# A two-layer hybrid trunk on one core: two scratch round trips issued one weight tile earlier, and eight more dummy matmuls

## The chip, the cores and the metric

The kernel runs on one core of one Trainium2 chip. The metric is the device time in microseconds of one execution. TensorE has two clock levels, 1.2 and 2.4 GHz; the profile gives the granted share of the higher one.

## The reference, cut to what matters

Two layers over 512 positions of width 1024. Each layer normalises x, projects it, runs four head groups of 256 columns, gates each with a SiLU path, projects the result back and adds it to x.

```python
def hybrid_layer(x, ...):
    h = rmsnorm(x, norm_w)
    proj = h @ w_in                          # 1024 x 4160
    p_rwkv, p_conv, p_moba, p_ret = jnp.split(proj, ...)
    y_rwkv = rwkv7_time_mix(p_rwkv...) * silu(gate)
    y_conv = short_conv_mix(p_conv...) * silu(gate)
    y_moba = moba_attention(p_moba...) * silu(gate)
    y_ret  = retention_chunkwise(p_ret...) * silu(gate)
    return x + concat(y_rwkv, y_conv, y_moba, y_ret) @ w_out
```

The RWKV-7 group is a recurrence over time, `state = state * w_t - (state kk_t) (kk_t a_t)^T + v_t k_t^T`. The kernel does it in chunks of 64 positions, and each chunk needs the inverse of a unit lower triangular 64x64 matrix per head, 32 matrices in all.

## The kernel before

Five engines run programs of their own and meet at semaphores. The activations stand transposed in `act_hi` and `act_lo` (a high part and the remainder), and `w_in` is read in 33 tiles of 128 columns (`TILES`), `w_out` in 8 (`OUT_SLOTS`); 41 per layer. A tile is a 1024x128 block of 512 KB, and its product with the activations takes 24 matmuls of 512 columns on TensorE: high by high (L711), low by high (L713), high by low (L714). The first two tiles, `k0` and `k1`, go in halves (L750 to L752).

A weight tile i takes four steps. SP loads it into one of two raw slots, `w_raw[:, i % 2]` (`load_weights`, L512), once tile i-2 has left that slot. ScalarE copies it rounded into one of four `w_hi` slots (`weight_high`, L1168), once TensorE is done with tile i-4; for the tiles `mv0`, `mv1`, `moba_g0` and `moba_g1` GpSimd does this instead (L656). GpSimd then writes the remainder to `w_lo` (L661) and counts up `w_split`, which both TensorE and SP's load of tile i+2 wait for. `weight_high` stands in ScalarE's program right behind the read of the projection four tiles before: that of `mq1` behind `rv1`, that of `mk0` behind `ret_g0`, that of `mk1` behind `ret_g1`. Each engine does its steps in the order of its program, and a step that waits holds what is behind it.

The order of steps is written out in `layer_steps`. The part that matters: scores 3, `rv1`, `to_rows kap` and `bet`, `block_rows 0`, `ret_g0`, `to_rows rv` and `alp`, `block_rows 1`, `ret_g1`, `to_rows rk`, `block_rows 2`, and then the tiles `mq0`, `mq1`, `mk0`, `mk1`, `mv0`, ... in quarters, with small steps between them. Behind the second quarter of `mq0` stands `retain_state` (L1033 on TensorE), which waits until ScalarE has copied both banks of `to_rows rk` (L1262); `retain_scores 0` (L1044) follows.

The inverses of 16x16 blocks are found by VectorE with one block per partition (`block_rows`, L1583 and L1584). To bring the blocks there and back, SP makes two round trips through DRAM. `blocks_out` waits for the scores' last read by VectorE (L1569), writes `a_scratch` with two DMAs, waits for them, and loads `A_blk`. `inverses_back` waits for `blocks_done` (the last L1584) and `blocks_turned` (L1590), writes `t_scratch` and `tt_scratch`, and reads each back with four DMAs. TensorE uses what came back in `inverse_x`, in the middle of `mk0`. All of these DMAs stand in the same queue of SP as the weight loads (L512), between them.

At the start TensorE makes the norm row (L692), turns two blocks of rows (L685), and does six dummy products of the identity with itself (L697) into the bank that `k0` then overwrites. Each dummy is two records in the trace.

Of the kernel before, what the change touches and what calls it, by code (L numbers as in the profile page):

```python
# [59 lines left out]
for _base, _names in ((RWKV, ("r", "k", "v")), (CONV, ("cb", "cc", "ch", "conv_g")),  # L60
                      (MOBA, ("mq", "mk", "mv", "moba_g")), (RET, ("rq", "rk", "rv", "ret_g"))):
    for _i, _n in enumerate(_names):
        for _p in range(2):
            TILE_COLS[f"{_n}{_p}"] = _base + G * _i + P * _p
TILES = ["k0", "k1", "wa", "r0", "r1", "v0", "v1", "rwkv_g0", "rwkv_g1",
# [246 lines left out]
def trunk_kernel(nc, x, norm_w, w_in, w_out, rwkv_mu, rwkv_w0, rwkv_w2, rwkv_a0, rwkv_a2, rwkv_k_k,  # L312
# [25 lines left out]
    with ExitStack() as ctx:  # L338
# [84 lines left out]
        def s(name):  # L423
            if name not in sem:
                sem[name] = ctx.enter_context(nc.semaphore(name))
            return sem[name]
# [16 lines left out]
        def at(name, layer, n=None):  # L443

            return s(name), layer * SIGNALS[name] + (SIGNALS[name] if n is None else n)

        def full(job, layer):
            b, nf, _, _ = locate(job, layer)
            return bank_full[b], nf + 1

        def read(job, layer, n=None):

            b, _, nr, readers = locate(job, layer)
            return bank_read[b], nr + (readers if n is None else n)
# [32 lines left out]
        def _(sp):  # L487
            def load(dst, src, name):
                sp.dma_start(dst, src).then_inc(s(name), 16)
# [7 lines left out]
            def load_weights(i):  # L497

                layer, j = divmod(i, n_stream)
                if i >= 2 + RAW:  # L500
                    sp.wait_ge(s("w_split"), i - RAW + 1)
                n = 2 * LORA if STREAM[j] == "wa" else P
                if j < len(TILES):
                    c = TILE_COLS[TILES[j]]
                    dst, src = w_raw[:, i % RAW, :, 0:n], w_in[layer, :, c:c + n]
                else:

                    a, pair = divmod(j - len(TILES), 4)
                    k = Y_ORDER[2 * pair]
                    dst = w_raw[:, i % RAW].rearrange("p k c -> p (k c)").rearrange("p (j c) -> p j c", j=2)  # L510
                    src = w_out[layer, k * P:(k + 2) * P, a * T:(a + 1) * T]
                sp.dma_start(dst, src.rearrange("(k p) c -> p k c", p=P)).then_inc(s(f"w_loaded{i % RAW}"), 16)  # L512
# [42 lines left out]
            def clear_inverses():  # L555

                sp.wait_ge(s("zeros"), 1)
                for scratch in (t_scratch, tt_scratch):
                    load(scratch.rearrange("m x -> (m x)").rearrange("(q y) -> q y", q=P), zeros, "cleared")

            def blocks_out(layer):

                sp.wait_ge(*read("scores311", layer))
                for c in range(2):
                    load(chunk_rows(a_scratch, c, 0, MATS), SC[head_rows(c), :, 128:192], "a_out")
                sp.wait_ge(s("a_out"), 32 * (layer + 1))
                load(A_blk, blocks_of(a_scratch), "blocks_in")

            def inverses_back(layer):

                sp.wait_ge(*at("blocks_done", layer))
                sp.wait_ge(s("cleared"), 32)
                load(blocks_of(t_scratch), T_blk, "t_out")
                sp.wait_ge(*at("blocks_turned", layer))
                load(blocks_of(tt_scratch), TT_blk, "tt_out")
                sp.wait_ge(s("t_out"), 16 * (layer + 1))
                for image in range(2):
                    for r in range(2):
                        load(Ti[head_rows(r), image], chunk_rows(t_scratch, r, 2 * HEADS * (image ^ r), 2 * HEADS), "t_back")
                sp.wait_ge(s("tt_out"), 16 * (layer + 1))  # L580
                for image in range(2):
                    for r in range(2):
                        load(TiT[head_rows(r), image], chunk_rows(tt_scratch, image, 2 * HEADS * (image ^ r), 2 * HEADS), "tt_back")

            def skew_bias():

                sp.wait_ge(s("bias_rows"), 1)


                load(bias_scratch.rearrange("h q c -> q h c")[:, :, 0:DIST], bias_rows, "bias_out")  # L590
                sp.wait_ge(s("bias_out"), 16)
                skewed = bias_scratch.rearrange("h q c -> h (q c)")[:, 0:P * DIST].rearrange("h (q c) -> q h c", c=DIST)
                load(bias[:, :, :], skewed[:, :, P - 1:P - 1 + T], "bias_back")

            i = 2 + RAW
            for layer in range(DEPTH):
                while i < (layer + 1) * n_stream:
                    j = i - layer * n_stream
                    if j == len(TILES) + 4:
                        sp.wait_ge(*full("moba_y1", layer))  # L600
                        weight = norm_w[layer + 1] if layer < DEPTH - 1 else final_norm_w
                        load(norm_next, weight.partition_broadcast(P), "next_loaded")
                        for n, t in enumerate(ROW_ORDER):

                            sp.wait_ge(*at("y_split", layer, 2 * n + 2))
                            if layer > 0:
                                sp.wait_ge(s("x_spill"), 16 * NT * layer)
                            load(x_rows[:, t, :], x_scratch[t] if layer > 0 else x[0, t * P:(t + 1) * P, :], f"x_back{t}")
                    if i == 9:
                        skew_bias()  # L610
                    if i == 12:
                        clear_inverses()
                    if j == TILES.index("mk0"):
                        blocks_out(layer)
                    if j == TILES.index("mv0"):
                        inverses_back(layer)
                    if j == TILES.index("mq0"):
                        sp.wait_ge(*full("rows_v1", layer))
                        for p in range(2):
                            sp.wait_ge(*read(f"bonus{p}", layer))  # L620
                        load(eps_page, ret_eps, "ret_eps")
                    load_weights(i)
                    i += 1
                if layer < DEPTH - 1:
                    for k in range(3):
                        load_weights(i)
                        i += 1
                    for t in range(NT):
                        sp.wait_ge(*read(f"o1_{t}", layer))
                        load(x_scratch[t], x_rows[:, t, :], "x_spill")  # L630
# [35 lines left out]
        def _(pe):  # L666
            mm = pe.matmul

            def begin(job, layer):
                b, nf, nr, _ = locate(job, layer)  # L670
                if nr > 0:
                    pe.wait_ge(bank_read[b], nr)
                return bank[b]
# [19 lines left out]
            turn(0, 0)  # L693
            turn(1, 0)
            b = begin("k0", 0)
            for _ in range(6):
                mm(b[:, 0:P], ident, ident, start=True, stop=True)  # L697

            for layer in range(DEPTH):
# [201 lines left out]
                def attend_turn(u):  # L901
                    first, n = unit_first(u), len(unit_blocks(u))
                    for hh in range(2):
                        pe.wait_ge(*at("prob_norm", layer, first + (hh + 1) * n))
                        b = begin(f"pt{u}_{hh}", layer)
                        for _, c0, w in unit_blocks(u):
                            for c in range(c0, c0 + w, P):
                                ins = pe.transpose(b[:, c:c + P], PB[:, hh, c:c + P], ident)  # L908
                        end(ins, f"pt{u}_{hh}", layer)
# [224 lines left out]
        def _(act):  # L1134
# [35 lines left out]
            for layer in range(DEPTH):  # L1170
# [110 lines left out]
                def attend_turn(u):  # L1281
                    w = sum(w for _, _, w in unit_blocks(u))
                    for hh in range(2):
                        act.wait_ge(*full(f"pt{u}_{hh}", layer))
                        go(PT[:, hh, 0:w], ps(f"pt{u}_{hh}", layer)[:, 0:w], ACT.Copy).then_inc(done(f"pt{u}_{hh}", layer), 1)
# [632 lines left out]
```

## Time and profile before

| | |
|---|---|
| median of 3 runs | 606.26 us (605.69 to 607.01) |
| the profiled execution: time, span | 607.01 us, 605.0 us |
| TensorE busy | 592.1 us, 98% of the span |
| VectorE, ScalarE, GpSimd busy | 371.6, 268.2, 248.1 us |
| DMA, mean | 107 GB/s |

The profiled execution is the slowest of the three, 0.75 us over the median, and 2.0 us of its time lie outside its span. In a busy row of TensorE a 512-column matmul stands with some 390 ns, but such matmuls start 227 ns apart: they overlap, so a full row of tenths does not say how dense the work is, and the starts do.

### The profile page before, as it was taken

The numbers are of one execution on the slowest core, as the hardware profiler recorded it, in microseconds if no ns is written. First come the engines' busy times: TensorE is split into PE (matmuls) and PEld (weight loads), VectorE is DVE, ScalarE is ACT, GpSimd is POOL, SyncE is SP. The second block draws the span as 40 slices with busy tenths as digits, with TensorE's granted clock in tenths as the row PEclk, the third lists the DMA queues.
The fourth block names the chain that finished last, engine by engine and source line by source line (L and its number), as shares of the span: only waits on it lengthen the run. The fifth ranks groups of instructions, "written<-read, shape, count | busy, mean of one in ns | idle before, by whom it ended". The sixth has DMA issues, their size and how long they took to land.

```text
span 605.0 us, 12039 instructions
## 1 busy us (share of the span) xinstructions
PE 592.1 (98%) x4946; PEld 477.2 (79%) x4946; DVE 371.6 (61%) x634; ACT 268.2 (44%) x534; POOL 248.1 (41%) x194
## 2 busy tenths in 40 slices
PE   7999999999999999999999999999999999999996
PEld 5977878887877777878898788888787777787884
DVE  5867976561358467782543797937233783779273
ACT  6284332423145456342766542233323535646153
POOL 5764553315713132444535455333184222236250
PEclk9999999999999999999999999999999999999998
DMA  9456534426222121255534433450633121223423
GB/s 283 148 146 195 182 89 115 103 43 151 72 73 71 36 70 38 71 174 172 157 112 135 105 85 94 126 125 5 153 98 79 38 70 37 70 65 121 164 69 139
DMA packets 103210, 64.69 MB, mean 107 GB/s; under 512 B 28992, under 2 KB 94068, under 8 KB 103029
## 3 DMA queue, kind: packets, MB, share of 16 engines
q1 hardware_dynamic: 103156, 63.93, 37.6%
q8 instruction: 39, 0.64, 0.4%
q14 instruction: 15, 0.11, 0.1%
HBM read 55.78 MB, written 8.14 MB: 106 GB/s over the span
## 4 chain that ended last, share of the span: by engine, by line
PE 92%; DVE 3%; DMA 1%; ACT 1%; issue 1%; POOL 1%; SPq 0%; DVEq 0%; ACTq 0%; POOLq 0%
PE bank L711 19%; PE bank L714 18%; PE bank L713 17%; PE bank L1094 5%; PE bank L1096 5%; PE bank L1095 5%; PE bank L827 2%; PE bank L897 2%; PE bank L924 2%; PE bank L908 2%; PE bank L685 1%; PE bank L882 1%; DVE pages L1460 1%; DVE pages L1503 1%; PE bank L842 1%; PE bank L750 1%
## 5 line engine op out<-in xcount | busy, mean ns | idle before, releaser
L661 POOL TENSOR_TENSOR w_lo<-w_raw,w_hi 128x512 fp32r<-128x512 f32 x156 | 214.4, 1395 | 282.9 <-ACT w_hi L1168 279.0
L711 PE MATMUL bank<-act_hi,w_hi 128*128 128x512 f32 x496 | 201.1, 406 | 1.0 <-DVE pages L1489 1.0
L714 PE MATMUL bank<-act_lo,w_hi 128*128 128x512 f32 x496 | 193.8, 391 | 0.0
L713 PE MATMUL bank<-act_hi,w_lo 128*128 128x512 f32 x480 | 187.4, 390 | 0.0
L711 PEld LDWEIGHTS bank<-act_hi,w_hi 128*128 128x128 f32 x496 | 93.1, 188 | 30.8 <-issue 11.8
L714 PEld LDWEIGHTS bank<-act_lo,w_hi 128*128 128x128 f32 x496 | 93.1, 188 | 20.0
L713 PEld LDWEIGHTS bank<-act_hi,w_lo 128*128 128x128 f32 x480 | 90.3, 188 | 16.4
L1168 ACT ACTIVATE w_hi<-w_raw 128x512 fp32r<-128x512 f32 x140 | 79.6, 620 | 49.7 <-DMA w_raw<-in_w_out_dram 30.0
L1246 ACT ACTIVATE pages<-bank 128x512 f32<-128x512 f32 x24 | 14.3, 597 | 87.5 <-PE bank L714 87.5
L1094 PE MATMUL bank<-w_hi,act_hi 128*128 128x512 f32 x128 | 50.1, 392 | 1.3 <-issue 1.3
L1096 PE MATMUL bank<-w_hi,act_lo 128*128 128x512 f32 x128 | 49.9, 389 | 0.0
L1095 PE MATMUL bank<-w_lo,act_hi 128*128 128x512 f32 x128 | 49.8, 389 | 0.0
L656 POOL TENSOR_TENSOR w_hi<-w_raw,constants 128x512 fp32r<-128x512 f32 (+1 forms) x20 | 20.9, 1044 | 37.4 <-DMA w_raw<-in_w_in_dram 32.8
L1799 DVE TENSOR_TENSOR x_or_y<-x_or_y,bank 128x512 f32<-128x512 f32 x16 | 10.9, 687 | 37.2 <-PE bank L1096 37.2
L1094 PEld LDWEIGHTS bank<-w_hi,act_hi 128*128 128x128 f32 x128 | 24.0, 188 | 6.9 <-issue 2.0
L1096 PEld LDWEIGHTS bank<-w_hi,act_lo 128*128 128x128 f32 x128 | 24.0, 188 | 5.0
L1095 PEld LDWEIGHTS bank<-w_lo,act_hi 128*128 128x128 f32 x128 | 24.0, 188 | 4.9
L1279 ACT ACTIVATE pages<-pages,small 128x128 f32<-128x128 f32 (+3 forms) x32 | 17.8, 558 | 17.8 <-DVE small L1632 17.7
L1229 ACT ACTIVATE x_or_y<-bank 128x512 f32<-128x512 f32 x16 | 9.6, 598 | 36.4 <-PE bank L714 36.4
L1627 DVE SCALAR_TENSOR_TENSOR pages<-bank,bias 128x128 f32<-128x128 f32 (+3 forms) x32 | 14.8, 485 | 14.9 <-PE bank L897 14.9
L1562 DVE SCALAR_TENSOR_TENSOR x_or_y<-x_or_y,bank 128x512 f32<-128x512 f32 x16 | 10.9, 683 | 13.8 <-ACT x_or_y L1229 13.8
L1489 DVE SCALAR_TENSOR_TENSOR pages<-bank,params,pages 128x511 f32<-128x511 f32 x12 | 8.9, 746 | 16.1 <-ACT pages L1183 16.1
(196 smaller groups left out, 894.3 us busy)
## 6 DMA issues: line engine op xcount, KB each, us to landing
w_raw<-in_w_in_dram SPq DMA_DIRECT2D x62, 512.0 KB, 4.0
w_raw<-in_w_out_dram SPq DMA_DIRECT2D x16, 512.0 KB, 3.8
pages<-in_x_dram SPq DMA_DIRECT2D x4, 512.0 KB, 6.0
x_or_y<-in_x_dram SPq DMA_DIRECT2D x4, 512.0 KB, 3.7
x_scratch<-x_or_y SPq DMA_DIRECT2D x4, 512.0 KB, 3.7
x_or_y<-x_scratch SPq DMA_DIRECT2D x4, 512.0 KB, 3.2
out_dram<-pages SPq DMA_DIRECT2D x8, 256.0 KB, 2.2
bias_scratch<-pages SPq DMA_DIRECT2D x1, 1280.0 KB, 7.4
```

The lines of the kernel that those rows point to most:

```text
L656: pool.tensor_tensor(w_hi[:, i % HI, k, 0:n], raw, const("one").unsqueeze(2).to_broadcast([P, H, n]), ALU.mult).then_inc(s("w_high_pool"), 1)
L661: ins = pool.tensor_tensor(low, raw, w_hi[:, i % HI, k, 0:n].bitcast(F32), ALU.subtract)
L711: mm(b[:, :], hi, act_hi[:, k, :], start=n == 0, stop=False)
L713: mm(b[:, :], lo, act_hi[:, k, :], start=False, stop=False)
L714: ins = mm(b[:, :], hi, act_lo[:, k, :], start=False, stop=n == KT - 1)
L1094: mm(b[:, :], act_hi[:, k, tc], hi[:, wc], start=first, stop=False)
L1095: mm(b[:, :], act_hi[:, k, tc], lo[:, wc], start=False, stop=False)
L1096: ins = mm(b[:, :], act_lo[:, k, tc], hi[:, wc], start=False, stop=last)
L1168: go(w_hi[:, i % HI, k, 0:n], w_raw[:, i % RAW, k, 0:n], ACT.Copy).then_inc(s("w_high"), 1)
L1246: go(dst, ps(job, layer)[:, :], ACT.Copy).then_inc(done(job, layer), 1)
L1279: go(pb, pb, ACT.Exp, bias=row_max[:, n:n + 1], accum_out=row_sum[:, n:n + 1]).then_inc(s("prob"), 1)
L1627: ins = stt(PB[:, hh, c0:c0 + w], ps(job, layer)[:, c0:c0 + w], 0.125, bias[:, 2 * p + hh, T - w:T], ALU.mult, ALU.add)
```

## The change

In SP's program `blocks_out` moves from ahead of the load of `mk0` to ahead of the load of `mq1`, and `inverses_back` from ahead of the load of `mv0` to ahead of the load of `mk1`, in both layers. The dummy products at the start go from 6 to 14.

```diff
@@ -610,9 +610,9 @@
                         skew_bias()
                     if i == 12:
                         clear_inverses()
-                    if j == TILES.index("mk0"):
+                    if j == TILES.index("mq1"):
                         blocks_out(layer)
-                    if j == TILES.index("mv0"):
+                    if j == TILES.index("mk1"):
                         inverses_back(layer)
                     if j == TILES.index("mq0"):
                         sp.wait_ge(*full("rows_v1", layer))
@@ -693,7 +693,7 @@
             turn(0, 0)
             turn(1, 0)
             b = begin("k0", 0)
-            for _ in range(6):
+            for _ in range(14):
                 mm(b[:, 0:P], ident, ident, start=True, stop=True)
```

SP's queue in the first layer, before. The pairs of loads (`w_raw`) are `mq0` and `mq1`, then `mk0` and `mk1`; the last row starts with `mv0`.

```order
L512 DMA w_raw<-in_w_in_dram 128x8x128 [waits w_split] x2
L489 DMA a_scratch<-pages 64x16x64 [waits bank3_read]
L489 DMA a_scratch<-pages 64x16x64
L489 DMA pages<-a_scratch 128x16x16 [waits a_out]
L512 DMA w_raw<-in_w_in_dram 128x8x128 [waits w_split] x2
L489 DMA t_scratch<-pages 128x16x16 [waits cleared,blocks_done]
L489 DMA tt_scratch<-pages 128x16x16 [waits blocks_turned]
L489 DMA pages<-t_scratch 64x8x64 [waits t_out]
L489 DMA pages<-t_scratch 64x8x64 x3
L489 DMA pages<-tt_scratch 64x8x64 [waits tt_out]
L489 DMA pages<-tt_scratch 64x8x64 x3
L512 DMA w_raw<-in_w_in_dram 128x8x128 [waits w_split] x12
```

The same stretch of SP's queue after the change:

```order
L512 DMA w_raw<-in_w_in_dram 128x8x128 [waits w_split]
L489 DMA a_scratch<-pages 64x16x64 [waits bank3_read]
L489 DMA a_scratch<-pages 64x16x64
L489 DMA pages<-a_scratch 128x16x16 [waits a_out]
L512 DMA w_raw<-in_w_in_dram 128x8x128 [waits w_split] x2
L489 DMA t_scratch<-pages 128x16x16 [waits cleared,blocks_done]
L489 DMA tt_scratch<-pages 128x16x16 [waits blocks_turned]
L489 DMA pages<-t_scratch 64x8x64 [waits t_out]
L489 DMA pages<-t_scratch 64x8x64 x3
L489 DMA pages<-tt_scratch 64x8x64 [waits tt_out]
L489 DMA pages<-tt_scratch 64x8x64 x3
L512 DMA w_raw<-in_w_in_dram 128x8x128 [waits w_split] x13
```

The load of `mq1` now stands behind the first round trip, in one pair with `mk0`, and the load of `mk1` behind the second, ahead of that of `mv0`.

ScalarE's program is the same in both kernels. Here are its rows from the copy of `ret_g1`'s bank on; the L1168 rows are the rounding of `mk1`, the L1262 rows the copies of `to_rows rk`, L1331 belongs to `retain_state`, and L1246 reads `mq0`:

```order
L1229 ACTIVATE x_or_y<-bank 128x512 [waits bank1_full]
L1168 ACTIVATE w_hi<-w_raw 128x512 [waits w_loaded0,bank1_full]
L1168 ACTIVATE w_hi<-w_raw 128x512
L1262 ACTIVATE pages<-bank 128x4x128 [waits bank6_full]
L1262 ACTIVATE pages<-bank 128x4x128 [waits bank7_full]
L1331 ACTIVATE pages<-bank 128x384 [waits rotated,bank4_full,const_b]
L1246 ACTIVATE pages<-bank 128x512 [waits bank3_full,bank0_full]
```

The landing of `mk1` (`w_loaded0`) is what the first L1168 waits for, and the four rows below stand behind it.

TensorE's program changes at the start alone:

```order
 L692 MATMUL bank<-pages,constants 128x512 x2
 L685 MATMUL bank<-constants,pages 128x128 x16
-L697 MATMUL bank<-constants 128x128 x6
+L697 MATMUL bank<-constants 128x128 x14
 L750 MATMUL bank<-act_hi,w_hi 128x256
 L751 MATMUL bank<-act_hi,w_lo 128x256
```

The eight more dummies stand ahead of the first matmul of `k0`.

## Rows read from the trace of the kernel before

**Rows 1.** The page: the chain that ended last, by engine.

```profile
PE 92%; DVE 3%; DMA 1%; ACT 1%; issue 1%; POOL 1%; SPq 0%; DVEq 0%; ACTq 0%; POOLq 0%
```

**Rows 2.** Waits of TensorE: total us, times, longest us.

```profile
PE bank L711 <- DVE pages L1489: 1.0, 1, 1.0
```

**Rows 3.** Timeline, TensorE and GpSimd at the start: start us, us, engine, line.

```profile
7.93 3.67 PE L685 MATMUL bank<-constants,pages 128*128 128x128 f32 x16 [1.29 <-DVE pages L1454]
...
11.39 2.70 PE L697 MATMUL bank<-constants 128*128 128x128 f32 x12
...
11.69 1.28 POOL L661 TENSOR_TENSOR w_lo<-pages,w_hi 128x512 fp32r<-128x512 f32 x1
...
13.81 0.40 PE L750 MATMUL bank<-act_hi,w_hi 128*128 128x256 f32 x1
...
15.36 1.03 PE L685 MATMUL bank<-constants,pages 128*128 128x128 f32 x8
```

**Rows 4.** Waits of SP's queue.

```profile
SPq L489 <- DVE pages L1584: 33.6, 2, 16.8
...
SPq L489 <- DVE pages L1569: 11.0, 2, 5.5
```

**Rows 5.** Timeline, SP's queue, first layer.

```profile
103.77 1.40 SPq L489 DMA_DIRECT2D a_scratch<-pages  x2
108.42 0.37 SPq L489 DMA_DIRECT2D pages<-a_scratch  x1
108.83 3.84 SPq L512 DMA_DIRECT2D w_raw<-in_w_in_dram  x2
129.54 0.37 SPq L489 DMA_DIRECT2D t_scratch<-pages  x1
...
138.04 1.25 SPq L512 DMA_DIRECT2D w_raw<-in_w_in_dram  x2
```

**Rows 6.** Timeline, VectorE: first and last row of the block inverses, first layer.

```profile
111.38 0.27 DVE L1579 MEMSET pages<- 128x256 f32 x1 [7.64 <-DMA pages<-a_scratch]
...
129.13 0.39 DVE L1584 TENSOR_REDUCE pages<-pages 128x15 f32<-128x225 f32 x1
```

**Rows 7.** Timeline, GpSimd: rounding of `mv0`, first and second layer.

```profile
143.18 1.04 POOL L656 TENSOR_TENSOR w_hi<-w_raw,constants 128x512 fp32r<-128x512 f32 x1 [16.30 <-DMA w_raw<-in_w_in_dram]
...
435.85 1.04 POOL L656 TENSOR_TENSOR w_hi<-w_raw,constants 128x512 fp32r<-128x512 f32 x1 [16.47 <-DMA w_raw<-in_w_in_dram]
```

**Rows 8.** Timeline, ScalarE: rounding of `mk1`, copies of `to_rows rk`, both layers.

```profile
123.40 1.14 ACT L1168 ACTIVATE w_hi<-w_raw 128x512 fp32r<-128x512 f32 x2
124.45 1.07 ACT L1262 ACTIVATE pages<-bank 128x512 f32<-128x512 f32 x2
...
415.90 1.14 ACT L1168 ACTIVATE w_hi<-w_raw 128x512 fp32r<-128x512 f32 x2
416.94 1.07 ACT L1262 ACTIVATE pages<-bank 128x512 f32<-128x512 f32 x2
```

**Rows 9.** Timeline, TensorE: `retain_state`, first and second layer.

```profile
126.41 1.08 PE L1033 MATMUL bank<-pages 128*64 128x64 f32 x24
...
418.90 1.08 PE L1033 MATMUL bank<-pages 128*64 128x64 f32 x24
```

**Rows 10.** Timeline, ScalarE: `mq1` rounded behind `rv1`, then `ret_g0`.

```profile
108.98 1.14 ACT L1168 ACTIVATE w_hi<-w_raw 128x512 fp32r<-128x512 f32 x2
110.02 2.05 ACT L1262 ACTIVATE pages<-bank 128x512 f32<-128x512 f32 x4
115.69 0.60 ACT L1229 ACTIVATE x_or_y<-bank 128x512 f32<-128x512 f32 x1 [3.62 <-PE bank L714]
```

**Rows 11.** Timeline, SP's queue, second layer: `mv0` and `mv1`.

```profile
430.51 1.32 SPq L512 DMA_DIRECT2D w_raw<-in_w_in_dram  x2
```

**Rows 12.** Two stretches at the end: length, busy by engine, PEclk, DMA share, GB/s.

```profile
599.00:601.00 2.00, 0.01 (x1) 0.00 (x0) 0.89 (x3) 1.13 (x4) 0.00 (x0) 1.00 0.51 193
601.00:605.00 4.00, 0.00 (x0) 0.00 (x0) 0.77 (x2) 0.72 (x1) 0.00 (x0) 0.50 0.44 166
```

## The prediction, made before the changed kernel was run

> **What bounds the kernel now.** I read the chain that ended last first: TensorE holds 92% of it [rows 1]. The waits of TensorE come next, because a busy share can hide gaps. Behind the start they hold one real stall, 1.0 us ahead of the projection of v1 [rows 2]; everywhere else the matmuls stand close. So TensorE's own stream sets the time, any pause put into it is paid in full, and a change to SP's queue can only win what TensorE now waits for on SP. That is nothing: no row of TensorE waits for a block that came back or for a weight tile in the middle of a layer.
>
> Then SP's own waits, to see whether its queue makes the blocks late. It doesn't: SP stands at the first round trip for 5.5 us per layer until VectorE has read the scores (L1569), and at the second for 16.8 us until VectorE has done the block inverses (L1584) [rows 4]. SP is early at both. To reach either wait one load sooner makes neither signal come sooner.
>
> **The two moves in SP's queue.** Removed and added is nothing; two round trips pass one load each, so two loads per layer become late. I take the times of before and ask who is waiting for these loads.
>
> *The load of mq1 behind blocks_out.* The scores are read at 103.77 us, A_blk is issued at 108.42, and the next load at 108.83 [rows 5]. There mq1's load will now stand, in one pair with mk0's. What a pair does is seen at mv0 and mv1: issued from 138.04 on, the first was usable at 143.18 [rows 5, 7], 5.1 us later. So mq1 lands at about 114.0. ScalarE wants it at 108.98 [rows 10] and will stand there for 5.0 us; behind it are the 2.05 us of copies for kap and bet and the read of ret_g0 at 115.69 [rows 10]. They end at 114.0 + 1.04 + 2.05 = 117.1, so the read of ret_g0 is 1.4 us late. TensorE needs the banks of kap for the transposes of alp, behind the eight of rv; eight take 1.03 us [rows 3], so that is about 115.7 + 0.7 = 116.4, and the kap copies, the first half of the 2.05, are over at 114.0 + 1.04 + 1.03 = 116.1. The next projection goes into the other bank. I take **0 us** for this move; what covers it is ScalarE's idle 3.62 us ahead of the read of ret_g0 [rows 10]. If the cover is gone (a landing over 0.3 us later than the pair shows), it costs the excess, 0 to 2 us per layer. Below nothing it can't go, as nothing of TensorE's waits is removed.
>
> *The load of mk1 behind inverses_back.* This is the large one. Before, mk1 was the second load of the pair at 108.83 [rows 5], and ScalarE rounded it at 123.40 [rows 8] without a wait. Now its load stands behind the wait for VectorE's last block row, which ends at 129.13 + 0.39 = 129.5 [rows 6], and behind the ten DMAs of the round trip, the first at 129.54. It takes the place in which mv0's load stood, 138.04 [rows 5]. It will be usable when mv0 was: at 143.18 [rows 7]. Block rows are not held by this (ScalarE's read of ret_g1, for which VectorE waits, stands ahead of the rounding), so the 129.5 holds, and nothing locks.
>
> Queued behind the rounding on ScalarE are the two copies of to_rows rk, L1262. They started 1.05 us behind the rounding and took 1.07 [rows 8]. They now end at 143.18 + 1.05 + 1.07 = 145.3. TensorE's retain_state waits for both and stood at 126.41 [rows 9]. With 0.15 us for the hand-over it starts at 145.45: **19.0 us** in which TensorE does nothing, as its program is in order and the quarters of mq0 that could fill the gap stand behind retain_state.
>
> The second layer has the same pattern: mv0's load at 430.51 [rows 11], usable at 435.85 [rows 7], so the copies end at 437.97 and retain_state starts at 438.1 instead of 418.90 [rows 9]: **19.2 us**.
>
> Nothing gives these back. The work that follows is TensorE's stream again; the blocks are back before it resumes. The next loads, mv0 right behind mk1 and mv1 behind mk1's split, come with TensorE 19 us further back relative to them, so mv0's rounding on GpSimd, which takes some 5 us with the remainder, gets more room.
>
> **What the pause does to the clock.** The last matmul is over at 599.0; from 599 to 601 us the granted clock is 1.00, from 601 on 0.50, the 1.2 GHz level [rows 12]. So 2.0 us of idleness were enough there, and a pause of 19 us will end at 1.2 GHz. How long TensorE stays there is seen only at the start. The column of the granted clock doesn't show the lower level there, but the spacing does: 16 transposes from 7.93 to 11.39 are 0.216 us apart, and 8 like them from 15.36 on stand 0.11 apart [rows 3]. The rise lies at about 13.8, in the last dummy. Counted from the first transpose that is 5.9 us of work at half speed, counted from the first dummy 2.5 us [rows 3]. Half of that time is lost: 1.2 to 3.0 us per pause. I take 2.5, near the upper end, because the work behind the pause begins with small matmuls and transposes as the start did: **5.0 us** for both, bounds 0 (if the first work behind it isn't bound by TensorE) and 7.
>
> **The eight more dummies.** The sixth ends where k0 starts, 13.81 [rows 3]. What k0 waits for, the split of its first tile, is done at 11.69 + 1.28 = 12.97 [rows 3], so the dummies already fill 0.8 us more than the wait, and the eight new ones lie wholly on the path: 16 records. At 2.4 GHz a 128-column record takes the 0.11 us of the later transposes: 1.75 us. At 1.2 GHz it takes the (13.81 - 11.39) / 12 = 0.20 us of the six: 3.2 us. As nothing ahead of the rise changes, I take the first, less 0.1 us because the split of k1 is no longer waited for: **1.65 us**. The third and fourth turns come later by this too, and VectorE's long chain to the stall of [rows 2] with them, so the 1.0 us of this stall stays; if it were absorbed, 1.0 would go. The gain side is nothing: the full clock is there when k0 starts.
>
> The Trainium skill, "TensorE: Matmul & The Clock Gate", Part 1: The HAM clock gate, says that the moment of the rise varies from run to run of one kernel. By that the rise could come behind k0's start in some runs, and there more dummies would take the time at half speed instead of useful work; the trace has one start only, in which the rise lies at the end of the six. By the page's reading the sum would be some 1.5 us higher in such a run, and it is no gain in any.
>
> **The sum.** Against the profiled execution's 607.0: 1.65 + 19.0 + 19.2 + 5.0 = 44.9 us, so 651.9. The median of the runs lies 0.75 us lower: 651.1. I put the forecast between them, at **651.5 us**, 7.5% over 606.26.
>
> **The rivals.**
>
> *The clock costs little.* The pauses are there, but what follows them is bound by hand-overs between engines, or the clock rises soon. For it: retain_state and the first scores behind the pause are small matmuls, whose copies TensorE may have to wait for anyway. Against it: the 512-column matmuls of mq0 stand right behind them. Time: 651.5 - 5.0 = 646.5, with 1.2 us each 649.
>
> *The first move stalls too.* If mq1 lands later than 114.3, by the contention of the pair with A_blk, the kap copies come behind TensorE's transposes in both layers, and the clock may stay. For it: A_blk and two loads are in flight within 1 us. Against it: A_blk is small. Time: 2 to 3 us per layer, 656 to 657.
>
> *No slower than before.* ScalarE has idle time, and a rounding that waits costs nothing as long as its copies end before retain_state needs them. They ended at 124.45 + 1.07 = 125.5 [rows 8], 0.9 us ahead of 126.41. So the point from which it decides is a landing of mk1 by 124.3; then the time is 607 + 1.6, or 606.5 if the dummies too are hidden. For it: 92% on TensorE, and all steps of ScalarE hidden so far. Against it: the landing is the end of the block inverses plus 13.6 us, so they would have to be over at 110.7, and VectorE only gets their input at 111.38 [rows 6].
>
> *The change brings the blocks sooner and a little time is won.* It needs SP to be late at its waits, and TensorE to wait for the blocks. Both are against the rows [rows 4, 2]. Time: at best 606.26 - 1 us.
>
> **How the numbers follow.** Forecast 651.5 as described, from 649.5 to 654: 0.62. Clock costs little, 645 to 649.5: 0.16. First move stalls too or the clock stays low longer, 654 to 659: 0.14. Other mechanisms, slower still or pauses partly filled: 0.05. No slower: 0.02; faster 0.01. The range is 645.5 to 657.5 and leaves out about 0.15. A measurement of this kernel can tell about 0.2%, 1.2 us, from no change. Slower by more than that: 0.97; within it 0.02; faster 0.01.
>
> **What would show it.** Right: in SP's queue the first load behind the eight reads of t and tt is followed by ScalarE's L1168, not GpSimd's L656; ScalarE's L1168 heads its waits with "DMA w_raw<-in_w_in_dram", some 50 us in four (19.8 and 19.9 for mk1, 5 each for mq1); TensorE has a wait of 19 us ahead of L1033 for L1262, twice; the granted clock is 0.50 from some 2 us into each pause until 2 to 6 us behind it; 28 records of L697 where 12 were, and k0 starts at 15.5. SP's wait for L1584 is about the same length per layer. Wrong: a TensorE without a pause at L1033 (then ScalarE was not held, or something else filled in), a pause of another length (then the landing is misjudged), or a pause at the transposes of alp (then the first move costs as well).

## The result and the profile after

The changed kernel takes 647.25 us in the median of 4 runs (646.94 to 647.59), the kernel before 606.51 beside it. The ratio is 1.0673, with a 95% interval of 1.0655 to 1.0692: 6.7% slower, 40.7 us. The profiled execution took 648.27 us with a span of 646.3, 41.3 more than the span before.

The waits of TensorE after the change answer to [rows 2] (total us, times, longest us):

```profile
PE bank L1033 <- ACT pages L1262: 34.3, 2, 17.3
...
PE bank L989 <- issue: 1.2, 1, 1.2
PE bank L908 <- issue: 0.6, 1, 0.6
PE bank L711 <- DVE pages L1489: 0.4, 1, 0.4
```

The first row is new and nearly the whole loss: two pauses at `retain_state`, which wait for ScalarE's copies of `to_rows rk`. The two rows put down to issue are new too and were in no step of the prediction. The stall ahead of v1's projection is 0.4 us where it was 1.0. That size belongs to the single execution as much as to the kernel: e1 below, whose start is that of the kernel before, has no such stall at all.

SP's queue around the second round trip, first layer, against [rows 5]:

```profile
109.25 1.69 SPq L512 DMA_DIRECT2D w_raw<-in_w_in_dram  x2
...
128.19 0.37 SPq L489 DMA_DIRECT2D t_scratch<-pages  x1
...
136.66 1.38 SPq L512 DMA_DIRECT2D w_raw<-in_w_in_dram  x2
```

ScalarE's timeline, against [rows 8] and [rows 10]:

```profile
114.50 1.15 ACT L1168 ACTIVATE w_hi<-w_raw 128x512 fp32r<-128x512 f32 x2 [5.01 <-DMA w_raw<-in_w_in_dram]
115.55 2.04 ACT L1262 ACTIVATE pages<-bank 128x512 f32<-128x512 f32 x4
117.46 0.62 ACT L1229 ACTIVATE x_or_y<-bank 128x512 f32<-128x512 f32 x1
...
123.32 0.60 ACT L1229 ACTIVATE x_or_y<-bank 128x512 f32<-128x512 f32 x1 [2.86 <-PE bank L714]
141.85 1.15 ACT L1168 ACTIVATE w_hi<-w_raw 128x512 fp32r<-128x512 f32 x2 [17.94 <-DMA w_raw<-in_w_in_dram]
142.91 1.06 ACT L1262 ACTIVATE pages<-bank 128x512 f32<-128x512 f32 x2
```

And TensorE's on both sides of the pause, against [rows 9], then of the second layer's:

```profile
126.50 0.39 PE L714 MATMUL bank<-act_lo,w_hi 128*128 128x512 f32 x1
144.23 1.79 PE L1033 MATMUL bank<-pages 128*64 128x64 f32 x24 [17.34 <-ACT pages L1262]
145.95 2.08 PE L1044 MATMUL bank<-pages 64*128 64x128 f32 x16
```

ScalarE reads ret_g1's bank at 123.32, has nothing it may do for 17.94 us because mk1 has not landed, and the two copies that TensorE waits for come right behind the rounding. At 144.23 TensorE goes on. Its 24 small matmuls take 1.79 us where they took 1.08.

The stretches of the pause show the clock (length, busy of PE, PEld, DVE, ACT, POOL, then PEclk, DMA share, GB/s):

```profile
126.80:132.10 5.30, 0.09 (x1) 0.00 (x0) 1.66 (x4) 0.00 (x0) 0.00 (x0) 1.00 0.43 49
132.10:144.20 12.10, 0.00 (x0) 0.00 (x1) 0.00 (x0) 2.12 (x4) 1.57 (x2) 0.50 0.75 173
144.20:149.10 4.90, 4.87 (x43) 4.37 (x44) 1.62 (x4) 0.49 (x1) 0.92 (x1) 0.50 0.41 107
149.20:154.00 4.80, 4.80 (x22) 3.82 (x21) 2.50 (x3) 0.60 (x1) 2.28 (x2) 1.00 0.00 0
```

The full clock stays for 5.2 us of idleness, from 126.9 to 132.1, then it is 1.2 GHz until 4.9 us behind the resumption. In the second layer the two are 5.0 and 5.1 us.

The 41.3 us can be split by the starts of TensorE's matmuls. From the first matmul of mq0 to that of mq1 it took 7.9 us in each layer before (123.50 to 131.37, 416.00 to 423.86), and 27.5 and 27.2 after (123.91 to 151.40, 438.12 to 465.33).

| part | us |
|---|---|
| up to the first matmul of mq0 | 0.4 |
| the two pauses | 34.5 |
| the low clock behind them: `retain_state` to mq1's first matmul takes 7.17 and 7.23, and 4.96 before | 4.5 |
| elsewhere, about the size of the two waits on issue | 1.9 |

The first row compares single executions. The traced one of the kernel before holds the stall of 1.0 us; against e1's trace, which has the same start and no stall, the changed kernel reaches mq0 1.5 us later (123.91 against 122.41).

### The profile page after: what moved, and what is told of

It is laid out like the page before. It is cut to its first block, busy times and chain, and to the rows that moved or that the text cites. A ratio compares the mean times of both kernels' runs of the same rounds, so it can differ in the third digit from the quotient of the medians.

```text
span 646.3 us, 12071 instructions
## 1 busy us (share of the span) xinstructions
PE 597.9 (93%) x4962; PEld 482.2 (75%) x4962; DVE 369.7 (57%) x634; ACT 268.7 (42%) x534; POOL 246.8 (38%) x194
## 4 chain that ended last, share of the span: by engine, by line
PE 73%; DMA 1%; issue 1%; SPq 1%; DVE 1%; ACT 1%; ACTq 0%; DVEq 0%
PE bank L711 15%; PE bank L714 13%; PE bank L713 13%; PE bank L1094 5%; PE bank L1095 4%; PE bank L1096 4%; PE bank L897 2%; PE bank L924 2%; PE bank L908 2%; PE bank L882 1%; PE bank L827 1%; PE bank L1044 1%; SPq L489 1%; DMA w_raw<-in_w_in_dram 1%; PE bank L1009 1%
## 5 line engine op out<-in xcount | busy, mean ns | idle before, releaser
L661 POOL TENSOR_TENSOR w_lo<-w_raw,w_hi 128x512 fp32r<-128x512 f32 x156 | 212.8, 1384 | 320.6 <-ACT w_hi L1168 319.2
L1168 ACT ACTIVATE w_hi<-w_raw 128x512 fp32r<-128x512 f32 x140 | 79.7, 621 | 93.6 <-DMA w_raw<-in_w_in_dram 51.8
L1246 ACT ACTIVATE pages<-bank 128x512 f32<-128x512 f32 x24 | 14.3, 597 | 92.0 <-PE bank L714 92.0
L1094 PE MATMUL bank<-w_hi,act_hi 128*128 128x512 f32 x128 | 50.2, 392 | 1.3 <-issue 1.3
L1033 PE MATMUL bank<-pages 128*64 128x64 f32 x48 | 3.6, 317 | 34.3 <-ACT pages L1262 34.3
L1033 PEld LDWEIGHTS bank<-pages 128*64 128x64 f32 x48 | 3.3, 222 | 35.1 <-issue 35.1
L1094 PEld LDWEIGHTS bank<-w_hi,act_hi 128*128 128x128 f32 x128 | 24.0, 188 | 6.9 <-issue 2.0
```

Source lines behind the costliest of these rows:

```text
L661: ins = pool.tensor_tensor(low, raw, w_hi[:, i % HI, k, 0:n].bitcast(F32), ALU.subtract)
L1094: mm(b[:, :], act_hi[:, k, tc], hi[:, wc], start=first, stop=False)
L1168: go(w_hi[:, i % HI, k, 0:n], w_raw[:, i % RAW, k, 0:n], ACT.Copy).then_inc(s("w_high"), 1)
L1246: go(dst, ps(job, layer)[:, :], ACT.Copy).then_inc(done(job, layer), 1)
```

## The experiments

### Which edit does it

**e1**, the kernel before with one line changed:

```diff
-                    if j == TILES.index("mv0"):
+                    if j == TILES.index("mk1"):
                         inverses_back(layer)
```

> The kernel before with the second round trip alone moved one load earlier. Theory (ScalarE stands at the rounding of mk1, and the copies of to_rows rk stand behind it): two pauses of TensorE of about 17.4 us ahead of L1033, each followed by some 5 us at 1.2 GHz that costs 2.2 us; 39 us in all, so 645 to 647 us. Rival (the three edits only cost together, for instance as mq1's late load pushes ScalarE first): clearly under 640 us.

Measured: 644.65 us, ratio 1.0635 (1.0619 to 1.0652), 38.9 us slower. Its waits of TensorE:

```profile
PE bank L1033 <- ACT pages L1262: 34.2, 2, 17.1
```

The loss is that of this one line, all but 2 us. The rival, that the edits only cost together, falls.

This trace also shows VectorE's block products (L1583) without GpSimd's remainder of mk1 beside them, which matters below:

```profile
123.12 0.40 DVE L1583 TENSOR_TENSOR pages<-pages 128x144 f32<-128x144 f32 x1
```

**e2**, the kernel before with the other:

```diff
-                    if j == TILES.index("mk0"):
+                    if j == TILES.index("mq1"):
                         blocks_out(layer)
```

> The kernel before with the first round trip alone moved one load earlier. Theory: ScalarE waits 5.0 us at the rounding of mq1 in each layer, the read of ret_g0 comes 1.8 us late, and TensorE doesn't notice: within 0.2% of before, no wait of TensorE at L827. Rival (the margin at the transposes of alp is gone): 1 to 4 us slower, with a gap in TensorE behind the projection of ret_g0.

Measured: 606.11 us against 605.80, ratio 1.0005 (0.9995 to 1.0015). ScalarE does stand at the rounding of mq1, and its next read comes late. In the first layer TensorE's transposes of rv and alp (L827) stand close to what is ahead and behind, 1.66 us from the first transpose to the next projection as before. In the second layer, the last two rows, it is 1.86 us where it was 1.67 before, so the cover is 0.2 us too short there:

```profile
114.23 1.15 ACT L1168 ACTIVATE w_hi<-w_raw 128x512 fp32r<-128x512 f32 x2 [4.84 <-DMA w_raw<-in_w_in_dram]
...
117.19 0.62 ACT L1229 ACTIVATE x_or_y<-bank 128x512 f32<-128x512 f32 x1
```

```profile
115.57 0.39 PE L714 MATMUL bank<-act_lo,w_hi 128*128 128x512 f32 x1
115.80 1.91 PE L827 MATMUL bank<-constants,pages 128*128 128x128 f32 x16
117.46 0.48 PE L711 MATMUL bank<-act_hi,w_hi 128*128 128x512 f32 x1
...
408.24 2.10 PE L827 MATMUL bank<-constants,pages 128*128 128x128 f32 x16
410.10 0.47 PE L711 MATMUL bank<-act_hi,w_hi 128*128 128x512 f32 x1
```

Two waits of ScalarE of one origin, a load passed by a round trip: 4.8 us cost next to nothing, 17.9 us (in the changed kernel) cost 17.3. The first fits, just, into ScalarE's idle time.

### Why a late load stops TensorE

**e4**, the changed kernel, with the load of mk1 as late as before but its rounding on GpSimd:

```diff
-POOL_HIGH = ("mv0", "mv1", "moba_g0", "moba_g1")
+POOL_HIGH = ("mk1", "mv0", "mv1", "moba_g0", "moba_g1")
```

> The changed kernel, with the rounding of mk1 given to GpSimd as that of mv0 is, so that ScalarE has nothing to wait for while the load is just as late. Theory (the cost is what stands behind the rounding on ScalarE, not the late load): GpSimd waits some 18 us for mk1's landing at 141.8, is done with it by 147, TensorE wants mk1 at about 151.8; no pause at L1033, the clock stays, 606.5 to 608 us. Rival (the late tile itself is what TensorE lacks): a pause ahead of mk1's or mv0's matmuls, 620 us or more.

Measured: 608.69 us, ratio 1.0039 (1.0025 to 1.0053); the forecast said 608 at the most. 38 us are gone although mk1 lands at the same point of SP's queue. GpSimd's timeline:

```profile
143.07 1.04 POOL L656 TENSOR_TENSOR w_hi<-w_raw,constants 128x512 fp32r<-128x512 f32 x1 [21.27 <-DMA w_raw<-in_w_in_dram]
```

and TensorE has no wait at L1033. So TensorE never lacked the tile; what it lacked were ScalarE's copies behind the rounding. The 2.4 us (by the ratio; 2.9 by the medians) that stay over the kernel before are the size of the dummies alone (e3, below). This version has the two moves of the change and costs no more than the dummies; it is also no faster than before, as nothing waited for the blocks.

**e5**, the changed kernel, with the rounding behind the copies on ScalarE:

```diff
                     go(XY[:, k, :], ps(job, layer)[:, :], ACT.Tanh, scale=0.5).then_inc(done(job, layer), 1)
-                    weight_high(job, layer)
+                    if job != "ret_g1":
+                        weight_high(job, layer)
...
                            go(rows[what][:, :, p * P:(p + 1) * P], src.rearrange("p (t c) -> p t c", t=NT), ACT.Copy).then_inc(done(job, layer), 1)
+                    if what == "rk":
+                        weight_high("ret_g1", layer)
```

> The changed kernel, with ScalarE's rounding of mk1 put behind the two copies of to_rows rk instead of ahead of them. Theory (order on ScalarE): retain_state starts at once at about 126.8, but its result's copy L1331 now stands behind the rounding, so the pause moves to retain_values (L1060), which waits for the state and which TensorE reaches some 7.8 us later; the pause shrinks from 17.4 to about 10 us per layer, 631 to 634 us. Rival (the late tile itself holds TensorE): no change, 647 us.

Measured: 636.20 us, ratio 1.0497 (1.0483 to 1.0511), above the 631 to 634 expected. The wait moved as expected:

```profile
PE bank L1060 <- DVE pages L1748: 23.3, 2, 11.7
```

```profile
133.65 0.39 PE L714 MATMUL bank<-act_lo,w_hi 128*128 128x512 f32 x1
145.76 1.55 PE L1060 MATMUL bank<-pages 128*64 128x128 f32 x12 [11.73 <-DVE pages L1748]
```

Each pause is 5.4 to 5.6 us shorter than in the changed kernel, and the total 10.7 us less by the two ratios. I had reckoned with 7.4 us each: ScalarE's copy of the state is followed by VectorE's prefix and its masking of the scores before TensorE may go on, and I had left that chain out. The rival (no change) falls. The load is as late as in the changed kernel: its price depends also on which step stands behind it.

### What the clock takes

**e6**, the changed kernel with the pause filled:

```diff
                     b = begin("ret_state", layer)
+                    for _ in range(74):
+                        mm(b[:, 0:P], ident, ident, start=True, stop=True)
+                    for q in range(2):
+                        pe.wait_ge(*read(f"rows_rv{q}", layer))
+                        pe.wait_ge(*read(f"rows_rk{q}", layer))
```

> The changed kernel with 74 dummy products of 0.22 us ahead of TensorE's wait for to_rows rk, 16.5 us that fit into the pause of 17.4. Theory (the pause drops the clock to 1.2 GHz, and 2.2 us are lost behind each): the copies of rk end when they did, the granted clock stays at 1.00 and mq0's end comes 2.2 us sooner in each layer, 642 to 643.5 us. Rival (what follows the pause is slow through hand-overs between engines, the clock doesn't matter): no change, 647 us.

Measured: 645.32 us, ratio 1.0646 (1.0631 to 1.0660), 1.6 us less than the changed kernel by the two ratios where 4 to 5 were expected. The clock did stay (granted 1.00 from 126 to 143.5 us), but the waits put down to issue grew:

```profile
PE bank L990 <- issue: 0.9, 1, 0.9
PE bank L989 <- issue: 0.8, 1, 0.8
PE bank L993 <- issue: 0.6, 1, 0.6
```

2.3 us in three places instead of 1.8 in two. That explains half a microsecond of the missing 3, no more. e9 fills the pause with fewer instructions.

**e9**, the same with wide dummies:

```diff
                     b = begin("ret_state", layer)
+                    for _ in range(19):
+                        mm(b[:, :], ident, const("cos"), start=True, stop=True)
+                    for q in range(2):
+                        pe.wait_ge(*read(f"rows_rv{q}", layer))
+                        pe.wait_ge(*read(f"rows_rk{q}", layer))
```

> The changed kernel with the pause filled by 19 wide products (512 columns, some 0.86 us each, 16.3 us) in place of 74 small ones: 36 instead of 148 more records per layer in TensorE's program. Theory (the clock costs 2.4 us per pause, and the small ones gave part of it back through gaps where TensorE waits for its next instructions): granted clock 1.00 through both pauses, 642.5 to 644 us, and fewer such gaps than with 74. Rival (a held clock is worth less than 2 us in all): 645 to 647 us.

Measured: 642.62 us, ratio 1.0608 (1.0593 to 1.0624): 3.9 us less than the changed kernel by the ratios. The pause and what follows:

```profile
125.75 16.48 PE L1028 MATMUL bank<-constants 128*128 128x512 f32 x38
142.68 1.05 PE L1035 MATMUL bank<-pages 128*64 128x64 f32 x24 [0.45 <-ACT pages L1264]
143.66 1.16 PE L1046 MATMUL bank<-pages 64*128 64x128 f32 x16
```

```profile
126.80:144.00 17.20, 16.75 (x66) 7.70 (x67) 0.76 (x2) 2.30 (x5) 2.49 (x2) 1.00 0.63 137
```

The `retain_state` matmuls take 1.05 us again, not 1.79, and from there to mq1's first matmul it is 4.92 us (142.68 to 147.60), not 7.17; in e6 it is 4.93 (143.88 to 148.81). So the low clock behind the pauses costs about 4 us, in agreement with 4.5 from the segments, and the rival (under 2 us) falls. The waits on issue stand in two places where e6 had three, as expected, but their sum is no smaller, 2.4 us. Both runs give the clock back alike; why the whole of e6 saves less than that of e9 stays open.

### What the dummies cost

**e3**, the kernel before with `range(14)` for `range(6)` at L696:

> The kernel before with 14 dummies in place of 6. Forecast of the prediction: 1.65 us slower. What the changed kernel's trace suggests: k0 starts 1.3 us later, but the stall of TensorE ahead of v1's projection (1.0 us) shrinks by 0.6, so 0.4 to 1.0 us slower.

Measured: 608.50 us, ratio 1.0040 (1.0026 to 1.0053): 2.4 to 2.7 us, above the 0.4 to 1.0 expected and above the prediction's 1.65. k0 starts 2.1 us later than in the trace of before, but the first matmul of mq0 only 0.5 (124.02 against 123.50). The stall of 1.0 us ahead of v1 is in the trace of before and not in this one. That isn't shown to be the dummies' doing: e1 has six dummies and no stall, and against its trace mq0 comes 1.6 us later (122.41). Behind mq0 stand these waits:

```profile
PE bank L989 <- issue: 0.9, 1, 0.9
PE bank L908 <- issue: 0.9, 1, 0.9
```

```profile
178.81 0.33 PE L990 MATMUL bank<-pages 64*64 64x64 f32 x4
180.08 0.28 PE L989 MATMUL bank<-pages 64*64 64x64 f32 x2 [0.94 <-issue]
```

In the middle of a dense row of 64-column matmuls, 160 us behind the dummies, TensorE stands for a microsecond with nothing to wait for. The profile's row on instruction transfers reads 39 packets before and 40 with the dummies:

```profile
q8 instruction: 40, 0.66, 0.5%
```

**e10** and **e11** ask whether the mere number of instructions does that. To the kernel before:

```diff
                 mm(b[:, 0:P], ident, ident, start=True, stop=True)
+            for _ in range(8):
+                mm(b[0:32, 0:1], ident[:, 0:32], ident[:, 0:1], start=True, stop=True)
```

with 24 in place of 8 in e11.

> The kernel before with 8 more dummies as in e3, but tiny ones (32x32 weights, one column), so that TensorE's program has as many more instructions and next to no more work. Theory (16 more records shift where TensorE's program is refilled into the dense stretches of 64-column matmuls): gaps of some 1 us at L989 and L908 put down to issue as in e3, 1.5 to 2.2 us slower than before. Rival (the gaps come from the time at which k0 starts or from the dummies' work): no such gaps, within 0.5 us of before.

Measured: 607.19 us, ratio 1.0024 (1.0014 to 1.0034). The 16 new records take 0.67 us at the start and k0 begins 0.1 us later than before, yet:

```profile
PE bank L991 <- issue: 1.2, 1, 1.2
PE bank L910 <- issue: 0.3, 1, 0.3
```

L991 and L910 are L989 and L908, moved by two lines. The waits stand where e3's do, 1.5 us together, and the time is 1.4 us over the kernel before, just under the 1.5 to 2.2 expected.

> The same with 24 tiny dummies, as many instructions as e8 has. Theory (the place of the refill): the gaps of e8, at L989, L990 and L993, return, 2 to 3.5 us slower than before. Rival: within 0.5 to 1 us of before.

Measured: 609.71 us, ratio 1.0059 (1.0047 to 1.0070), 3.6 us for 24 tiny ones, just above the 2 to 3.5 expected. Its waits on issue are 2.3 us together, the longest of them:

```profile
PE bank L991 <- issue: 1.1, 1, 1.1
PE bank L992 <- issue: 0.7, 1, 0.7
```

The rivals don't hold: in e10 the dummies do next to no work and k0 starts 0.1 us later, and the waits are there.

**e8**, 30 dummies of full size:

> The kernel before with 30 dummies. 24 more than six are 48 records of 0.112 us, 5.4 us at 2.4 GHz. The stall ahead of v1 can absorb 0.6 us at the most, as VectorE's chain to it is pushed by the later turns: 4.5 to 5.5 us slower. Rival (the slack at the start is larger, since much of the first 50 us isn't bound by TensorE): under 3 us slower.

Measured: 613.53 us, ratio 1.0124 (1.0111 to 1.0138), 7.5 us, above the range expected. Its waits on issue, at L989, L990 and L993, are 2.8 us together, and the first matmul of mq0 starts 2.9 us later than before.

**e7**, no dummy at all:

> The kernel before without any dummy. k0's first tile is split at 13.0 us, so k0 starts 0.8 us sooner than before. If the clock rises at 12.6 to 13.9 as in the two traces at hand, whatever TensorE does: 0.3 to 0.8 us faster or the same. If the rise needs the dummies' work: k0 runs at 1.2 GHz for 2 to 3 us more, 1 to 1.5 us slower than the first case, so 0 to 1 us slower than before.

Measured: 606.61 us against 606.23, ratio 1.0004 (0.9993 to 1.0015). Without them the clock doesn't hold. Three stretches of its start:

```profile
11.10:14.50 3.40, 1.37 (x12) 1.18 (x10) 2.53 (x5) 3.14 (x8) 3.24 (x4) 1.00 1.15 263
14.50:17.90 3.40, 3.40 (x19) 3.40 (x18) 2.80 (x6) 1.34 (x3) 3.32 (x3) 0.50 0.92 298
17.90:25.00 7.10, 7.10 (x60) 6.93 (x60) 5.12 (x9) 1.37 (x4) 6.79 (x9) 1.00 0.47 134
```

TensorE idles 2.0 us for the split of k0's tile, and from 14.5 to 17.9 us, busy all the time, it runs at 1.2 GHz. The first tiles come up to 0.9 us later, and yet no loss can be told in the time. In this trace there is no stall ahead of v1; that the stall took the delay up is argued and not shown, as e1 has none either. The six dummies buy a full clock from which this kernel gains nothing that can be measured, and cost nothing either.

### A try at the stall ahead of v1

**e12**, the kernel before, with the derived parameters ahead of the bias rows on VectorE:

```diff
-            for bucket, start, stop in bucket_runs():
-                ins = dve.tensor_copy(...)
-            ins.then_inc(s("bias_rows"), 1)
             for l in range(DEPTH):
                 dve.wait_ge(*read(f"params{l}", -1))
...
+            for bucket, start, stop in bucket_runs():
+                ins = dve.tensor_copy(...)
+            ins.then_inc(s("bias_rows"), 1)
```

> The kernel before, with VectorE making the derived parameters ahead of the 7 us of bias row copies instead of behind them, a try at the 1.0 us stall of TensorE ahead of v1's projection. ScalarE's first reads and the weight stream come 5 us sooner, but VectorE's own chain to the stall starts 1.4 us later. If the stream of weights and ScalarE hold the stall: up to 1 us faster. If VectorE's chain does: 0 to 1.5 us slower.

Measured: 607.19 us, ratio 1.0018 (1.0009 to 1.0027), 1.1 us slower. There is no stall ahead of v1 in this trace. One of the same kind stands ahead of r0's projection, from 31.8 to 33.1 us, and is longer:

```profile
PE bank L711 <- DVE pages L1489: 1.4, 1, 1.4
```

It is VectorE's chain that TensorE waits for there too, in line with the second of the two cases expected. No version tried here is faster than the kernel before.

## Why the prediction was right, and where its terms missed

It said 651.5 us, with a range of 645.5 to 657.5; the measured 647.25 lies in it, 4 us below the likeliest value. It doesn't lie in the band of 649.5 to 654, which had 0.62, but in that of the rival "clock costs little", which had 0.16 and which the traces refute: the time alone would have pointed to the wrong cause. By its own steps:

*What bounds the kernel, and that SP is early at both waits*: held. With SP free sooner it waited for the same signals, L1569 now 8.0 us at the longest (5.5 before) and L1584 17.2 (16.8).

*The move of blocks_out costs 0*: held but for 0.2 us, e2. The read of ret_g0 came at 117.46, 1.4 us behind where the dummies alone would have put it, as reckoned. The reckoned margin of 0.3 us rests on a sum that doesn't come out (eight transposes in 1.03 us, then 0.7 us for them), and in the second layer it wasn't there: from the first transpose to the next projection TensorE took 1.87 us in the changed kernel (429.88 to 431.75) and 1.67 before. The rival in which this move stalls for 2 to 3 us per layer falls.

*The move of inverses_back stops ScalarE at the rounding of mk1, and TensorE at retain_state*: held in place, in number and in what releases it; e1, e4 and e5 show the cause. **The size was off**: 19.0 and 19.2 us were forecast, 17.3 and 17.0 measured. The step that failed is "the 129.5 holds". The block rows of VectorE ended sooner, so SP wrote `t_scratch` at 128.19 and not at 129.54 + 0.4. The reason was in the trace of before and I had not looked at it: GpSimd's remainder of mk1 ran there beside two of the block products. VectorE's timeline before:

```profile
124.22 1.52 DVE L1583 TENSOR_TENSOR pages<-pages 128x144 f32<-128x144 f32 x1
125.77 0.30 DVE L1584 TENSOR_REDUCE pages<-pages 128x12 f32<-128x144 f32 x1
126.11 1.10 DVE L1583 TENSOR_TENSOR pages<-pages 128x169 f32<-128x169 f32 x1
```

and after, when that work of GpSimd had moved to 142.63:

```profile
124.63 0.40 DVE L1583 TENSOR_TENSOR pages<-pages 128x144 f32<-128x144 f32 x1
125.06 0.30 DVE L1584 TENSOR_REDUCE pages<-pages 128x12 f32<-128x144 f32 x1
125.40 0.47 DVE L1583 TENSOR_TENSOR pages<-pages 128x169 f32<-128x169 f32 x1
```

1.12 + 0.63 = 1.75 us. `t_scratch` was written 1.35 us sooner than before although TensorE was 0.4 us further back, which is the same 1.75 us. e1 and e2 confirm it. In e1, where only the load of mk1 is late, the 128x144 product takes 0.40 us as well (shown above); in e2, where mk1 is rounded in time, GpSimd's remainder starts at 124.48 and the product is as slow as before:

```profile
124.53 1.52 DVE L1583 TENSOR_TENSOR pages<-pages 128x144 f32<-128x144 f32 x1
```

The prediction's 0.15 us for the hand-over had no row behind it; from the end of the copies (142.91 + 1.06) to 144.23 it is 0.26.

*The low clock behind each pause, 2.5 us*: held, 2.2 and 2.3 us by the segments and about 4 for both by e9. The rival that it costs little falls. One sign missed: the clock was to fall some 2 us into each pause and fell at 5.2 and 5.0, which cost nothing as the pauses were longer.

*The dummies, 1.65 us*: the size was off. In the two traces that it compares, k0 starts 1.3 us later (15.13 against 13.81) and mq0 0.4. "The 1.0 us of this stall stays" doesn't fit them, since 0.4 us of the stall is left; but the stall comes and goes between executions of one start (e1), so how much of it the dummies absorb isn't shown. And the 1.8 us of issue waits were in no step. The prediction took the 1.0 us for the only stall behind the start; the trace of before has waits on issue as well, 1.3 us at L1094 and 0.5 at L985. By the times of e3 the dummies cost 2.4 to 2.7 us in all.

*The sum*: 1.65 + 38.2 + 5.0 = 44.9 forecast against the profiled execution; 0.4 + 34.5 + 4.5 + 1.9 = 41.3 measured. Not slower, or faster because the blocks come sooner: both fell, as the rows had said.

## What to carry to other kernels

Before moving a transfer ahead in an issuing queue, ask who waits at its wait: if the queue already stands there idle, the move wins nothing and delays every load that it passes, by the whole wait. Then follow that load not to the engine that uses the data but to the first in-order engine that touches it, and to what stands behind that step; here two short copies per layer, 1.1 us together, came to hold TensorE for 34 us. Warm-up work that outlasts the wait it covers lies on the path, and here even its six-dummy form buys nothing that can be measured.

## What was not expected of the hardware

**Waits on issue move with the number of instructions.** In the dense rows of 64-column matmuls TensorE stood for 0.7 to 1.6 us at a time at L989 or L990 in every kernel whose program had grown by 16 records or more (the changed kernel, e3 to e6, e8 to e11), and not in the traces of before, e1, e2, e7 and e12. (All traces have 1.2 to 1.3 us on issue at L1094, and before and e2 have 0.5 and 0.2 at L985.) e10 and e11 show that the number matters and not the work. That a refill of TensorE's program falls into these rows is the likely cause, argued from the instruction queue's packets, not shown. The Trainium skill, "Runtime: NRT & Kernel Launch", Instruction fetch mechanics, says that programs are refilled in blocks of 16 KiB and that crossing one is mostly hidden; the 39 and 40 packets of 0.64 and 0.66 MB here agree with the block's size, and if the cause is right, the 1.2 us is a crossing that wasn't hidden.

**VectorE's products slow down beside GpSimd.** 1.52 us against 0.40 for the same 128x144 product, and 0.30 both times for the reduction behind it, in the rows of the section above. The Trainium skill, "SBUF — State Buffer", SBUF: two separate sides, says that a VectorE operation with two SBUF inputs and a GpSimd operation that reads SBUF lock each other out; the rows agree, as the product has two such inputs and the reduction one. Who comes first can differ between executions: VectorE's L1502, ahead of the stall of v1, took 1.68 us in the trace of before with four of GpSimd's L661 beside it in 5.04, and 0.69 in e1 with the four in 5.54. That is 1.0 us, the size of the stall that e1 doesn't have.

**The fall of the clock is not always as soon.** It took 2.0 us of idleness at the end of the run before, and 5.2 us in the pause of the changed kernel. In e7 TensorE idled for 2.0 us, worked again from 13.3 on, and the clock fell at 14.5 and rose at 17.9. The rise at the start doesn't come at one time either: the same 28 dummy records took 3.80 us in the changed kernel and 4.54 in e3.
